# Second block in a new order, wide gate blocks, and forget gates in one product

**Profiler page.** One profiled execution on the slowest core, in us unless ns is written; L12 is line 12 of the kernel. 1 busy time (PEld: TensorE's weight loads), 2 busy tenths in 40 slices (PEclk: granted clock), 3 DMA queues, 4 the chain that ended last, 5 costly groups with the idle time before them and its releaser, 6 DMA issues.

```text
span 3334.9 us, 54057 instructions
## 1 busy us (share of the span) xinstructions
PE 3231.6 (97%) x21836; PEld 3000.1 (90%) x21836; DVE 2106.8 (63%) x3258; ACT 1525.1 (46%) x2132; POOL 30.7 (1%) x44
## 2 busy tenths in 40 slices
PE   7999998999999997999999999999999999999998
PEld 7999998999999997999889888888888888888886
DVE  3458977545545567455776688777666566666566
ACT  4454444444444445444444444454444444444444
POOL 0000000000000000000000000000000000000000
PEclk9999999999999998999999999999999999999999
DMA  9335534454555542533345566666667766666663
GB/s 281 139 127 177 183 133 156 179 188 176 188 177 186 204 177 100 178 114 127 114 163 179 167 207 206 212 211 212 227 227 255 280 245 241 239 245 240 245 222 133
DMA packets 108266, 638.88 MB, mean 192 GB/s; under 512 B 11616, under 2 KB 28160, under 8 KB 38960
## 3 DMA queue, kind: packets, MB, share of 16 engines
q1 hardware_dynamic: 100368, 591.44, 49.9%
q0 software_dynamic: 7472, 44.57, 3.8%
q10 hardware_dynamic: 240, 0.25, 0.0%
HBM read 597.42 MB, written 38.80 MB: 191 GB/s over the span
## 4 chain that ended last, share of the span: by engine, by line
PE 91%; DVE 5%; ACT 1%; DMA 1%; issue 1%; DVEq 0%; ACTq 0%; SPq 0%
PE bank L411 14%; PE bank L375 14%; PE bank L376 14%; PE bank L377 14%; PE bank L412 7%; PE bank L1060 7%; PE bank L1059 7%; PE bank L1058 7%; PE bank L1026 2%; DVE wlo L360 2%; PE bank L538 1%; DMA raw<-stream 1%; PE bank L535 1%; ACT whi L354 1%; DVE dacc L1128 1%
## 5 line engine op out<-in xcount | busy, mean ns | idle before, releaser
L360 DVE TENSOR_TENSOR wlo<-raw,whi 128x1024 fp32r<-128x1024 f32 x1056 | 1287.4, 1225 | 1118.2 <-ACT whi L354 1117.0
L354 ACT CAST whi<-raw 128x1024 fp32r<-128x1024 f32 x1056 | 1103.1, 1048 | 1206.2 <-PE bank L377 679.3
L375 PE MATMUL bank<-xboth,whi 128*128 128x256 f32 x2912 | 832.8, 286 | 19.3 <-DVE wlo L360 16.0
L376 PE MATMUL bank<-xboth,whi 128*128 128x256 f32 x2912 | 827.0, 284 | 0.0
L377 PE MATMUL bank<-xboth,wlo 128*128 128x256 f32 x2912 | 826.9, 284 | 0.0
L411 PE MATMUL bank<-xboth,whi 128*128 128x512 f32 x2048 | 727.0, 399 | 0.0
L375 PEld LDWEIGHTS bank<-xboth,whi 128*128 128x128 f32 x2912 | 562.2, 193 | 21.2 <-issue 16.3
L412 PE MATMUL bank<-xboth,wlo 128*128 128x256 f32 x2048 | 573.1, 280 | 0.0
L376 PEld LDWEIGHTS bank<-xboth,whi 128*128 128x128 f32 x2912 | 562.4, 193 | 0.3
L377 PEld LDWEIGHTS bank<-xboth,wlo 128*128 128x128 f32 x2912 | 562.0, 193 | 0.0
L411 PEld LDWEIGHTS bank<-xboth,whi 128*128 128x128 f32 x2048 | 384.6, 188 | 89.7
(11 more groups left out here) (403 smaller groups left out, 3583.0 us busy)
## 6 DMA issues: line engine op xcount, KB each, us to landing
raw<-stream SPq DMA_DIRECT2D x528, 1024.0 KB, 4.8
up_activations<-ust SPq DMA_DIRECT2D x128, 128.0 KB, 5.1
gate_matrix<-gstage POOLq DMA_DIRECT2D x8, 2048.0 KB, 14.5
gslice<-gate_matrix POOLq DMA_DIRECT2D x8, 2048.0 KB, 10.8
uin<-up_activations SPq DMA_DIRECT2D x32, 512.0 KB, 5.6
relative_band<-cband POOLq DMA_DIRECT2D x1, 3072.0 KB, 36.9
xraw<-xt SPq DMA_DIRECT2D x1, 2048.0 KB, 7.8
cbias<-relative_band POOLq DMA_DIRECT2D x1, 2048.0 KB, 20.1
```

Of the source, the lines that this page charges most:

```text
L354: nc.scalar.copy(whi[b.half][:, k, :], raw[b.raw][:, k, :]).then_inc(hi_done, 1)
L360: nc.vector.tensor_tensor(wlo[b.half][:, k, :], raw[b.raw][:, k, :], whi[b.half][:, k, :].bitcast(f32), ALU.subtract).then_inc(lo_done, 1)
L375: nc.tensor.matmul(o, whi[b.half][:, k, :], rhi[:, r, :], start=i == 0, stop=False)
L376: nc.tensor.matmul(o, whi[b.half][:, k, :], rlo[:, r, :], start=False, stop=False)
```

**Starting point.**

| | us |
|---|---|
| median of 3 runs | 3334.78 (3332.74 to 3339.86) |
| profiled execution: its own time, and its span | 3336.6, 3334.9 |
| TensorE busy | 3231.6 (97% of the span) |
| VectorE busy | 2106.8 (63%) |
| ScalarE busy | 1525.1 (46%) |
| chain that ended last, TensorE's share | 91% |
| chain that ended last, VectorE's share | 5% |

**Computes.**

```python
def first_block(x, ...):                     # four gated branches over (256 tokens, 2048)
    h = jnp.einsum('bsd,de->bse', x, w_in[l])
    ...
    gates = jax.nn.sigmoid(g_logits.reshape(b, s, N_BRANCH, D_MODEL))
    branches = (y_a, y_b, y_c, y_d)
    merged = gates[:, :, 0] * jnp.einsum('bsc,cd->bsd', branches[0], w_branch[l, 0])
    for i in range(1, N_BRANCH):
        merged = merged + gates[:, :, i] * jnp.einsum('bsc,cd->bsd', branches[i], w_branch[l, i])
    out = jnp.einsum('bsd,de->bse', merged, w_out[l])
    x = layer_norm(ALPHA * x + out, ln_g[l], ln_b[l])
...
def ssd_group(z, xbc, dt_raw, ...):          # conv of 4 taps, then the scan, 16 heads of 64
    xbc = jax.nn.silu(conv4(xbc) + conv_b)
    xs, Bm, Cm = jnp.split(xbc, [SSD_INNER, SSD_INNER + SSD_GROUPS * SSD_STATE], axis=-1)
    dt = jax.nn.softplus(dt_raw + dt_bias)
    y = ssd_chunked(xs, dt, -jnp.exp(a_log), Bm, Cm) + d_skip[:, None] * xs
    y = y * jax.nn.silu(z)
    y = y * lax.rsqrt(jnp.mean(y * y, axis=-1, keepdims=True) + EPS)    # over each of 2 groups
    return y * ssd_norm_w
def fox_group(q, k, v, f_raw, fox_f_bias):   # attention with forget gates, 16 heads of 64
    log_f = jax.nn.log_sigmoid(f_raw + fox_f_bias)
    cum = jnp.transpose(jnp.cumsum(log_f, axis=1), (0, 2, 1))
    for i in range(l // Q_BLOCK):
        s = jnp.einsum('bqhd,bkhd->bhqk', q[:, qs:qe], k[:, :qe])
        s = s + cum[:, :, qs:qe, None] - cum[:, :, None, :qe]
        p = jax.nn.softmax(jnp.where(mask, s, -jnp.inf), axis=-1)
        outs.append(jnp.einsum('bhqk,bkhd->bqhd', p, v[:, :qe]))
def peer(h, wq, k1, k2, u, v):               # top-16 experts of 16384, 8 heads
    q = (t @ wq).reshape(T, PEER_HEADS, 2, PEER_KEY_DIM // 2)
    s1 = jnp.einsum('thd,hnd->thn', q[:, :, 0], k1)
    ...
# x = first_block(x); x += [ssd_group, fox_group](rmsnorm(x) @ w_in_2) @ w_out_2; x += peer(rmsnorm(x)); rmsnorm
```

**Patch.**

- Second block: two pairs of key and query blocks are computed ahead. In each of the first six attention steps the key and query block of two steps later and two xbc blocks run beside it; three z blocks follow, and the other five z blocks and the eight output blocks of the attention half run beside the scan, one in every scan step.
- The dt and forget arithmetic on VectorE is spread over the last values blocks.
- Forget gates: instead of a product with cum and another with its negative, one f32 product of a tile (cum in the lower partitions, ones in the upper) with a row that ScalarE makes per head. The mask is added by an fp32r product.
- Scan: the first group's norm is taken inside the loop; the first two output blocks of the scan half are split by group, so the first half of both needs only the first group.
- Gate blocks of the merge: the wide form. ScalarE copies the low half out, VectorE adds the two halves, ScalarE applies the sigmoid a block later.
- Key scores of the expert layer are computed among the query blocks and after the first up block.

```diff
          ("b_v", 8), ("b_u", 8), ("b_gate", 8), ("a_in", 8), ("a_gate", 8), ("a_pool", 1),
-         ("merge", 96), ("w_out", 16), ("dtf", 1), ("fv", 8), ("fk", 8), ("fq", 8), ("xbc", 12),
-         ("z", 8), ("w_out2", 16), ("wq", 16), ("experts", 256)]
+         ("merge", 96), ("w_out", 16), ("dtf", 1), ("fv", 8), ("second", 36),
+         ("w_out2", 16), ("wq", 16), ("experts", 256)]
 FIRST, NBLOCKS = {}, 0
 for _name, _count in ORDER:
     FIRST[_name] = NBLOCKS
     NBLOCKS += _count
 COUNT = dict(ORDER)
+LEAD = [("fk", 0), ("fq", 0), ("fk", 1), ("fq", 1)]
+BESIDE_F = {}
+for _c in range(8):
+    _keys = [("fk", _c + 2), ("fq", _c + 2)] if _c < 6 else []
+    BESIDE_F[_c, 0] = _keys or [("z", 2 * _c - 12)]
+    BESIDE_F[_c, 1] = [("xbc", 2 * _c), ("xbc", 2 * _c + 1)] if _c < 6 else [("z", 1)] if _c == 6 else []
+BESIDE_SSD = [("z", _i) for _i in range(3, 8)] + [("fox", _i) for _i in range(8)]
+SECOND = LEAD + [_b for _c in range(8) for _i in range(2) for _b in BESIDE_F[_c, _i]] + BESIDE_SSD
+AT = {_b: FIRST["second"] + _i for _i, _b in enumerate(SECOND)}
+assert len(SECOND) == COUNT["second"] + 8 and AT["fox", 0] == FIRST["w_out2"]
 SLICES = 8
 CHUNKS = 128
 UP, DOWN = FIRST["experts"], FIRST["experts"] + CHUNKS
...
     dtfs = ar("dtfs", [128, T], 96)
     cum = ar("cum", [128, T], 97)
-    ncum = ar("ncum", [128, T], 98)
+    forget_q = ar("forget_q", [128, T], 98)
+    forget_sel = ar("forget_sel", [128, HEADS], 101.25)
+    forget_row = [ar(f"forget_row{i}", [128, T], (62.5, 106)[i]) for i in range(2)]
+    ident_r = ar("ident_r", [128, 128], 102, f32r)
+    cmask_r = ar("cmask_r", [128, 128], 102.5, f32r)
     cumT = ar("cumT", [128, NT, 128], 99)
     dtT = ar("dtT", [128, NT, 128], 100)
     acol = ar("acol", [128, 8], 101)
...
-    yssd = ar("yssd", [128, WC, T], 48)
+    yssd = ar("yssd", [128, WC, T], 80)
...
@@ -522,7 +536,8 @@
 
             return 2 * heads_before(name)
 
-        def attend_pe(pe, name, q, k, kchunk, vt, prob, probT, extra, beside):
+        def attend_pe(pe, name, q, k, kchunk, vt, prob, probT, extra, beside, lead=lambda i: None,
+                      heads=lambda c: None):
 
 
 
@@ -538,8 +553,11 @@
                         ins = nc.tensor.matmul(o[:, lo + a:lo + b], l, r, start=False, stop=i == len(more) - 1)
                 ins.then_inc(sem("att_scores"), 1)
 
+            heads(0)
             scores(0, 0)
             scores(0, 1)
+            lead(0)
+            lead(1)
             for c in range(WC):
                 for par in range(2):
                     pe.wait_ge(sem("att_prob"), heads_before(name) + 2 * c + par + 1)
@@ -550,6 +568,7 @@
                                                   ident[:, :])
                     ins.then_inc(sem("att_turned"), 1)
                 if c + 1 < WC:
+                    heads(c + 1)
                     scores(c + 1, 0)
                     scores(c + 1, 1)
                 beside(c, 0)
@@ -562,7 +581,7 @@
                                      stop=True).then_inc(sem("att_sums"), 1)
                 beside(c, 1)
 
-        def attend_dve(dve, st, name, prob, small, o, gate, sinks, beside):
+        def attend_dve(dve, st, name, prob, small, o, gate, sinks, beside, lead=lambda: None):
             def maxima(c):
                 for par in range(2):
                     m = small[:, 8 * par:8 * par + 2]
@@ -592,6 +611,7 @@
                                             ALU.mult).then_inc(sem("att_prob"), 1)
             maxima(0)
             scaled(0)
+            lead()
             for c in range(WC):
                 if c + 1 < WC:
                     maxima(c + 1)
@@ -608,7 +628,8 @@
                         nc.vector.tensor_copy(dst, bank(6 + par)[p0:p1, 0:T]).then_inc(sem("att_o"), 1)
                 beside(c, 1)
 
-        def attend_act(act, name, prob, probT, small, sinks, beside):
+        def attend_act(act, name, prob, probT, small, sinks, beside, rows=lambda c: None,
+                       lead=lambda: None):
             def exponentials(c):
                 for par in range(2):
                     act.wait_ge(sem("att_max"), heads_before(name) + 2 * c + par + 1)
@@ -623,13 +644,18 @@
                     if sinks:
                         nc.scalar.activation(small[:, 8 * par + 6:8 * par + 8], nm, ACT.Exp,
                                              bias=vcol("sinks", 2 * c + par)).then_inc(sem("att_sink"), 1)
+            rows(0)
             exponentials(0)
+            rows(1)
+            lead()
             for c in range(WC):
                 for par in range(2):
                     act.wait_ge(sem("att_turned"), heads_before(name) + 2 * c + par + 1)
                     nc.scalar.copy(probT[par][:, :, :], bank(6 + par)[:, 0:384]).then_inc(sem("att_probT"), 1)
                 if c + 1 < WC:
                     exponentials(c + 1)
+                if c + 2 < WC:
+                    rows(c + 2)
                 beside(c, 0)
                 beside(c, 1)
 
...
-                    product(pe, b, xhi, xlo)
+                    product_wide(pe, b)
                     return
...
-            product(pe, Block(FIRST["fk"]), xhi, xlo, ready=lambda k: pe.wait_ge(sem("rms_lo"), k // 4 + 1))
-            blocks(pe, pst, FIRST["fk"] + 1, 7, by_x)
 
             def turn_chunks(name, src):
 
...
+
+                by_x(Block(AT[name, i]), 0, 0)
+            product(pe, Block(AT["fk", 0]), xhi, xlo, ready=lambda k: pe.wait_ge(sem("rms_lo"), k // 4 + 1))
             wait_evacuated(pe, "fv")
             turn_chunks("fv_turned", fv)
-            for n in range(8):
-                by_x(Block(FIRST["fq"] + n), 0, 0)
-                if n == 1:
-                    pe.wait_ge(sem("cum_ready"), 1)
-                    pe.wait_ge(sem("fvtok_ready"), 4)
-                    for i, src in enumerate((cum, dtfs)):
-                        for j in range(NT):
-                            ins = nc.tensor.transpose(bank(6)[:, 256 * i + 128 * j:256 * i + 128 * j + 128],
-                                                      src[:, 128 * j:128 * j + 128], ident[:, :])
-                    ins.then_inc(sem("cum_turned"), 1)
-            pe.wait_ge(sem("cumT_ready"), 1)
-            wait_evacuated(pe, "fq")
-            pe.wait_ge(sem("cmask_ready"), 1)
+            by_name("fq", 0)
+            by_name("fk", 1)
+            pe.wait_ge(sem("cum_ready"), 1)
+            pe.wait_ge(sem("fvtok_ready"), 4)
+            for i, src in enumerate((cum, dtfs)):
+                for j in range(NT):
+                    ins = nc.tensor.transpose(bank(6)[:, 256 * i + 128 * j:256 * i + 128 * j + 128],
+                                              src[:, 128 * j:128 * j + 128], ident[:, :])
+            ins.then_inc(sem("cum_turned"), 1)
...
-                f = 32 + 2 * c + par
                 w = 128 + 128 * qt
-                return [(cum[:, 128 * qt:128 * qt + 128], ident[:, f:f + 1].to_broadcast([128, w]), 0, w),
-                        (ident[:, f:f + 1].to_broadcast([128, 128]), ncum[:, 0:w], 0, w),
-                        (ident[:, :], cmask[:, :], w - 128, w)]
+                pe.wait_ge(sem("forget_ready"), 2 * c + par + 2)
+                return [(forget_q[:, 128 * qt:128 * qt + 128], forget_row[par][:, 0:w], 0, w),
+                        (ident_r[:, :], cmask_r[:, :], w - 128, w)]
+
+            def lead_f(i):
+
+                by_name("fq", 1) if i == 0 else pe.wait_ge(sem("cumT_ready"), 1)
+
+            def heads_f(c):
+
+                for name in ("fk", "fq"):
+                    block_out(pe, AT[name, c])
 
             def beside_f(c, i):
-                by_x(Block(FIRST["xbc"] + 2 * c + i), 0, 0)
+                for name, n in BESIDE_F[c, i]:
+                    by_name(name, n)
             attend_pe(pe, "f", fq, fk, lambda c: c, lambda j, c: fvtok[:, j, 128 * c:128 * c + 128], fprob, fprobT,
-                      forgetting, beside_f)
+                      forgetting, beside_f, lead_f, heads_f)
 
             def by_half(b, part):
 
@@ -922,19 +960,21 @@
                     product(pe, b, mhi, mlo, ks=range(8 * h, 8 * h + 8), k0=8 * part, cols=T * h, first=h == 0,
                             last=h == 1)
 
-            def beside_ssd(first, end):
-
-                for n in range(first, end):
-                    if n < 4:
-                        by_x(Block(FIRST["z"] + 4 + n), 0, 0)
-                    else:
-                        by_half(Block(FIRST["w_out2"] + n - 4), 1)
-            beside_ssd(0, 1)
+            def beside_ssd(i):
+
+                name, n = BESIDE_SSD[i]
+                if name == "fox":
+                    if n == 0:
+                        pe.wait_ge(sem("branch_done"), branch("done", "f"))
+                    by_half(Block(AT[name, n]), 1)
+                else:
+                    by_name(name, n)
+            beside_ssd(0)
             pe.wait_ge(sem("att_exp"), 4 * HEADS)
             pe.wait_ge(sem("att_o"), 2 * HEADS)
             pe.wait_ge(sem("xconv_ready"), 1)
```

(235 more changed lines are left out.)

104 lines of the change are left out of this document (50 added, 54 removed).

**After the run.** The edit saved 1.3% of the run time.

| | before | changed |
|---|---|---|
| median, us | 3336.91 (4 runs, 3332.74 to 3339.86) | 3288.32 (4 runs, 3286.72 to 3290.21) |
| changed / before | | 0.9865 (95% interval 0.985 to 0.988) |
| span of the profiled execution, us | 3334.9 | 3288.1 |
| TensorE busy, us | 3231.6 | 3202.0 |
| VectorE busy, us | 2106.8 | 2126.6 |

What follows compares the result with a forecast made beforehand. TensorE was taken to bound the kernel. Gates 7, forget products 20, idle 16 and clock 5, less 5 given back by VectorE, made 43 us of gain: 3292 us predicted, range 3274 to 3312.

Steps and rivals of the forecast that it cites:

- Wide gates, 7 us: Merge: 64 gate blocks in the wide form save some 0.1 us each, 6 to 9 us, taken as 7.
- Forget products, 20 us: Attention's forget terms: 44 us before, one f32 product (16 us) and mask (4 us) after; 24 us less, counted as 20.
- Idle time, 16 us of 22.7: Second block: four stretches where TensorE pauses lose 22.7 us in all; 16 us of that is won back.
- 5 of clock: Same four stretches: lower granted clocks cost about 9 us more, partly inside the pauses; 5 us is won back.
- The covered wait for the low part: Behind the attention: z blocks cover TensorE's wait for the attention output's low part; within the 16 us of idle.
- The end of the scan: A block in the last step, first group's norm inside the scan and split first pair cover it; within 16 us idle.
- Two pairs of key and query blocks ahead: Start of attention: query and key blocks two pairs ahead cover TensorE's pause there; within the 16 us of idle.
- the key scores: Expert layer: they leave the end of the query product, as part of removing idle time; within the 16 us.
- Five us given back by VectorE in the dense scan: Scan: VectorE gets norm work inside an already dense scan, which costs 5 us of the gain.

**Why the prediction was right in its total, and where its terms missed.**

**What made the kernel faster.** No single part did. The program became 48.6 us shorter (3336.9 to 3288.3 us; in two later groups of runs the kernel before took 3332.6 and 3331.8 us, against which it is 44.3 and 43.5) because TensorE, which bounds it, has less to do (forget products and wide gate blocks) and stands still less at several places of the second block, with less low clock behind the pauses. The largest part is the forget products: with the three f32 products put back, and TensorE again adding both gate terms and the mask in f32, the kernel took 3299.8 us, 11.5 us more. Then come the dt arithmetic spread over the values blocks (put back in one piece, the stretch of values takes 51.3 us against 44.6), the wide gates (6.8 us of the merge), the low part of the attention output moved behind the first scan step (6.3 us of its stretch), and the scan's end (3.6 us). The order of keys and queries, the first item of the change, is worth nothing: with all but one of them ahead of the attention again the kernel took 3290.2 us, between 3288.4 and 3292.1, against 3288.3.

**Forecast 3292 us, measured 3288.** The sum was 7 + 20 + 16 + 5 - 5 = 43 us. That it came so close is in part luck: an oversized term (the forget products, 8.5 us too much) and a missing one (the dt arithmetic, 7 us) nearly cancel.

- *Wide gates, 7 us: right.* The forecast took the block price of the merge and of the up projection from the count of weight remainders in long windows, 0.1 us apart. With narrow gates put back the merge grew from 552.5 to 559.3 us. Mean durations of the page before would have misled: 399 and 280 ns for the two wide products and 286, 284 and 284 ns for the three narrow ones suggest 175 ns less for each of 16 chunks, 2.8 us a block and 179 us in all.
- *Forget products, 20 us: the mis-sized term.* It was read from busy times of groups (44 us before, 20 after). The distance between the scores of two heads, 2.41 us with the old form and 1.48 with the new, gives 14.9 us, and that between whole steps of two heads, 29.85 and 28.08 us, gives 14.2. A wait of 2.0 us for the first of the rows that ScalarE now makes for each head takes some back; 11.5 us were measured. The price was to be had from the trace of before: there two records of a 256-column f32 product follow each other at 0.43 us in all, and the reading by busy time added a piece of each record's tail that runs under the next.
- *Idle time, 16 us of 22.7, and 5 of clock, less 5 given back: the size nearly right, one reason wrong and one half right.* Between the values and the up projection the two traces differ by 13.7 + 6.0 + 5.1 + 6.6 - 1.5 = 29.9 us, and less 11.5 for the forget products that is 18 us where 16 were forecast. The waits of that stretch fell from 22.6 to 11.7 us, 11 us less, which is the 16 less the 5 given back; the rest is clock and what isn't attributed. The covered wait for the low part is confirmed, with 3.35 us of pause and some 3 us of low clock behind it. The end of the scan is confirmed in kind and gained 3.6 us. Two pairs of key and query blocks ahead were to cover the start of attention. The 4.2 us of waits that were there, 2.1 for a query block and 2.1 for the first softmax, are gone, but others took their place: 2.0 us for ScalarE's row and 1.2 us without a named cause. With the three forget products put back only the 1.2 us are left. With all keys and queries but one ahead the new waits are there too (2.4 and 1.2 us), so they don't come from the order. And the key scores were to help by leaving the end of the query product. With them at the end again the 2.9 us pause stayed away; what that kernel still had of the change was that the first scores wait for four query blocks and not for all sixteen.
- *Five us given back by VectorE in the dense scan: right in kind.* The changed kernel waits 1.6 us for the norm in the loop, where the kernel before had no wait, and 3.9 us at the first split pair, where the kernel before waited 1.6 us for the low part. Its third wait, 3.0 us for the scan's matrix, is not of this kind: 2.4 us of it stand at the last scan step, where the kernel before waited 4.6 us.
- *The dt arithmetic: a missed term of 7 us.* The forecast priced pauses in windows from 1400 us on and had no term for this item of the change. The 8.7 us wait of TensorE for a weight remainder lies ahead of them, where VectorE did a chain of twelve steps for dt and the forget gates before it made that remainder. Moving the steps between the later values blocks left 3.1 us of waits and took away the lower clock behind the pause; with the steps back in one piece the wait was 8.4 us again. The diff said that they move, and TensorE's waits of before named the line.

**Left over.** 3.1 us lie ahead of the first changed instruction, where both kernels have the same instructions. In the window of 100 to 150 us the clock was 0.90 in the profiled execution before and 0.93 in the changed one, which makes some 1.5 us, half of it. The changed kernel and its six variants reached the end of this part at 595.8 to 597.9 us, the one execution before at 598.9; that this is scatter is likely and not shown. The undone parts add up to 6.8 + 6.7 + 11.5 + 6.3 + 3.6 = 34.9 us of 43.8 us behind that point (11.5 by medians, the others each in its own stretch). Some 5 us belong to the query product's end, 4.5 of them as a pause and the low clock with it in the trace of before, and not by a run of their own; about 4 us, some 2 of them in the attention and 1.5 in the scan, aren't attributed.

**The clock.** A pause can cost TensorE more than its length. With the low part put back early it stood still for 3.35 us and was then busy for 10 us at a granted clock of 0.70, a mix of 2.4 and 1.2 GHz, where the changed kernel has 1.00 in the same window. The Trainium skill, page "TensorE: Matmul & The Clock Gate", section "HAM oscillation — how this bites in real kernels", tells the same of a kernel that pauses for its loads: work after a pause starts at the lower clock. This trace agrees. Not every pause does it: the changed kernel stood still for 1.6 us between 1600 and 1610 us, 2.4 us between 1620 and 1630 and 2.6 us between 1640 and 1650, the last going on for another 1.2 us, 3.9 us in all; the clock fell only behind that one (0.67 in the window from 1650 to 1660 us). Nor does the same pause always do it: with the three forget products put back the same 2.4 us wait at the last scan step was followed by a low clock (0.83 from 1630 to 1640 us), and so it was with the low part put back early. At the start of the attention the clock fell behind the 2.0 us wait in the changed kernel (0.89 from 1330 to 1345 us) and stayed at 1.00 behind the same wait in the kernel with the scan's old end. In the mean the granted clock went from 0.987 of 3334.9 us to 0.991 of 3288.1 us.

**What to carry to other kernels.**

Price a removed matmul by the distance between the starts of its neighbours or by blocks in a long full window, not by the busy time or mean duration of its group. Where one engine bounds the program, go through the list of its waits over the whole stretch that the diff touches, earlier stages too, and find for each wait the line of the diff that removes it: here three plain moves (arithmetic spread over blocks, a subtraction moved behind one step, a block in the last step) gave 6.7, 6.3 and part of 3.6 us, and moving nearly all keys and queries back ahead of the attention cost nothing, because TensorE is full within the attention in either order. A pause of 3.35 us cost 6.3 us where TensorE was otherwise full, and one of 2.4 us cost its own length in one execution and more in another; so price a pause by its length and up to as much again, and look at the clock in the window behind it.

**What the runs showed of the hardware.**

GpSimd's mask over 128x512 floats took 2.61 us before and 0.62 us in the changed kernel:

```profile
L764 POOL TENSOR_SCALAR_AFFINE_SELECT cb<-cb x1: 619/619/619, 1557.0 to 1557.0; 128x512 f32<-128x512 f32 x1
```

With VectorE's subtraction of the low part moved back to the same moment it took 2.61 us again:

```profile
1557.61 2.28 DVE L1543 TENSOR_TENSOR mlo<-fo,mhi 128x2048 fp32r<-128x2048 f32 x1
1557.76 2.61 POOL L764 TENSOR_SCALAR_AFFINE_SELECT cb<-cb 128x512 f32<-128x512 f32 x1 [239.80 <-DVE cb L1541]
```

The mask starts 0.15 us behind the subtraction, ends 0.48 us after it, and takes four times as long as in the changed kernel, where VectorE works beside it too, but on operations that read a PSUM bank. In all six kernels with the subtraction elsewhere the mask took 0.62 us. The subtraction lost nothing: 2.28 us beside the mask, 2.29 away from it. The Trainium skill, page "GPSIMD Engine Reference", section "Key points", says that GpSimd shares its SBUF interfaces with VectorE and meets contention when a VectorE instruction has two SBUF inputs; the subtraction has two, and the trace agrees. Here the trace has no instruction waiting for the mask, so the time it lost did not reach the end.
